# Decoder layer with stick-breaking attention: the order in which the first four value units are computed

**Profile.** How to read it: one execution, slowest core, us unless ns; L and a number is a source line. 1 busy time by engine, 2 the same in 40 slices (tenths; PEclk the granted TensorE clock), 3 DMA queues, 4 the chain that set the end, 5 groups by cost and what they waited for, 6 DMA issues and landing times.

```text
span 331.0 us, 6739 instructions; the slowest of 8 cores (328.1 to 331.0 us)
## 1 busy us (share of the span) xinstructions
PE 316.3 (96%) x2878; PEld 212.5 (64%) x2878; DVE 217.1 (66%) x337; ACT 184.8 (56%) x252; POOL 55.2 (17%) x50
## 2 busy tenths in 40 slices
PE   6499999999999999999999999999999999999991
PEld 2288644854488857588886578547876467775440
DVE  2654555749843764752767876476989987686276
ACT  3544363537635555543575776947689576557221
POOL 2200000002110010120221012122422312231403
PEclk9589999999999999999999999999999999999997
DMA  5999920077730211212322543120344322000003
GB/s 117 298 324 319 320 103 0 2 181 219 192 113 0 72 59 65 63 45 86 99 93 66 132 133 122 62 65 12 110 129 134 129 64 66 2 1 2 0 2 127
DMA packets 11839, 34.17 MB, mean 103 GB/s; under 512 B 1568, under 2 KB 3104, under 8 KB 11808
## 3 DMA queue, kind: packets, MB, share of 16 engines
q1 hardware_dynamic: 11808, 33.73, 34.1%
HBM read 32.68 MB, written 1.05 MB: 102 GB/s over the span
## 4 chain that ended last, share of the span: by engine, by line
PE 92%; DVE 3%; DMA 2%; SPq 1%; POOL 0%; issue 0%; DVEq 0%
PE proj L739 74%; PE arg L787 5%; PE o_acc L816 4%; PE arg L765 4%; DMA raw<-in_w_blocks_dram 2%; PE sums L781 2%; PE arg L852 2%; SPq L637 1%; DVE stats L1240 1%; DVE raw L1236 1%; DVE raw L1250 1%; POOL w_hi L1310 0%; PE proj L852 0%; DVE raw L1278 0%; DVE w_lo L1048 0%
## 5 line engine op out<-in xcount | busy, mean ns | idle before, releaser
L1300 POOL TENSOR_TENSOR wt_lo<-wt,wt_hi 128x640 f16<-128x640 f32 (+11 forms) x24 | 42.4, 1765 | 229.1 <-ACT wt_hi L957 229.1
L739 PE MATMUL proj<-w_hi,xt_hi 128*128 128x256 f16 x256 | 71.6, 280 | 6.2 <-DVE w_lo L1048 6.2
L739 PE MATMUL proj<-w_lo,xt_hi 128*128 128x256 f16 x256 | 71.4, 279 | 0.0
L739 PE MATMUL proj<-w_hi,xt_lo 128*128 128x256 f16 x256 | 71.3, 278 | 0.0
L739 PE MATMUL proj<-xo_hi,w_hi 128*128 128x256 f16 (+1 forms) x192 | 53.3, 277 | 0.0
L739 PE MATMUL proj<-xo_hi,w_lo 128*128 128x256 f16 (+1 forms) x192 | 53.2, 277 | 0.0
L739 PE MATMUL proj<-xo_lo,w_hi 128*128 128x256 f16 (+1 forms) x192 | 53.2, 277 | 0.0
L739 PE MATMUL proj<-xt_hi,w_hi 128*128 128x512 f16 x128 | 48.6, 380 | 0.0
L739 PE MATMUL proj<-xt_lo,w_hi 128*128 128x512 f16 x128 | 48.5, 379 | 0.0
L739 PE MATMUL proj<-xt_hi,w_lo 128*128 128x512 f16 x128 | 48.5, 379 | 0.0
L1048 DVE SCALAR_TENSOR_TENSOR w_lo<-raw,w_hi 128x1024 f16<-128x1024 f32 (+2 forms) x31 | 34.8, 1131 | 6.8 <-POOL w_hi L1310 3.6
(11 more groups left out here) (118 smaller groups left out, 492.5 us busy)
## 6 DMA issues: line engine op xcount, KB each, us to landing
raw<-in_w_blocks_dram SPq DMA_DIRECT2D x20, 512.0 KB, 4.3
raw<-in_x_blocks_dram SPq DMA_DIRECT2D x8, 512.0 KB, 4.7
raw<-in_w_out_dram SPq DMA_DIRECT2D x8, 512.0 KB, 4.1
v_all<-in_x_blocks_dram SPq DMA_DIRECT2D x5, 512.0 KB, 9.0
k_all<-in_w_blocks_dram SPq DMA_DIRECT2D x5, 512.0 KB, 11.2
v_all<-in_w_blocks_dram SPq DMA_DIRECT2D x3, 512.0 KB, 12.8
raw<-in_x_own_dram SPq DMA_DIRECT2D x4, 288.0 KB, 13.5
raw<-in_x_own_rows_dram SPq DMA_DIRECT2D x2, 512.0 KB, 4.7
```

Of the source, the lines that this page charges most:

```text
L739: last = mm(proj[bank(u)][:, cols], lhs, rhs, start=start, stop=stop, skip_group_check=True)
L1300: nc.gpsimd.tensor_tensor(seen(wt_lo[:, n % 2, :], n), seen(wt[:, :], n), seen(wt_hi[:, n % 2, :], n), ALU.subtract).then_inc(wtl_done, 1)
```

**Starting point.**

| what | before |
|---|---|
| time, median of 3 runs | 332.35 us (331.39 to 332.43) |
| the profiled execution's own time | 332.81 us |
| its span on the slowest core (core 1) | 331.0 us |
| TensorE busy | 316.3 us (96%) |
| TensorE's share of the chain that ended last | 92% |
| VectorE / ScalarE / GpSimd busy | 217.1 / 184.8 / 55.2 us |
| mean granted TensorE clock, dies 0 and 1 | 0.981 / 0.986 |
| span, dies 0 and 1 (median of cores) | 329.9 / 328.9 us |

**Task.**

```python
def reference(x, w_in, conv_w, w_out, ln_gain, ln_bias):
    h_res = x                                        # (1, 2048, 1024), one layer
    proj = jnp.einsum('bsd,de->bse', h_res, w_in[layer])
    b_c, c_c, h_c, z_c, q, k, v, z_a = jnp.split(proj, 8, axis=-1)
    conv_out = jax.nn.silu(z_c) * _short_conv(b_c, c_c, h_c, conv_w[layer])
    attn_out = jax.nn.silu(z_a) * _stick_breaking_attention(q, k, v)
    mix = jnp.concatenate([conv_out, attn_out], axis=-1)
    sub = jnp.einsum('bse,ed->bsd', mix, w_out[layer])
    return _layer_norm(DEEPNORM_ALPHA * h_res + sub, ln_gain[layer], ln_bias[layer])
```

**Change tried.** The four value units of the last key tile are computed part by part: chunks 0-1 of all four, then 2-3 of all four, then 4-7. They keep four banks open; units 2 and 3 use the two banks of `arg[0]`. Token blocks 13 and 12 are now loaded in three parts as well, and the 24 leading loads come in the order of the parts. ScalarE makes all high parts; GpSimd makes none.

```diff
+TOP = NKT - 1
+SIDE_BY_SIDE = 4
+FIRST_BLOCKS = range(NTB - SUB, NTB)
 PARTS = [slice(0, 2), slice(2, 4), slice(4, DCH)]
...
     if kind == "v":
         _, g, t, half = unit
         top = t * SUB + SUB - 1 - 2 * half
+        if t == TOP:
+            return [(part.start * PIECES // DCH, [x_loads(top)[i], x_loads(top - 1)[i]] +
+                     [w_loads(G_V, HP * g + j)[i] for j in range(HP)]) for i, part in enumerate(PARTS)]
...
 SPLITS = {
-    -55: [('x', 15, 0), ('w', 6, 1, 0), ('w', 6, 0, 0), ('x', 15, 1), ('w', 6, 0, 1), ('w', 6, 1, 1), ('x', 15, 2), ('w', 6, 0, 2), ('w', 6, 1, 2), ('x', 14, 0), ('x', 14, 1), ('w', 6, 2, 0), ('x', 14, 2), ('w', 6, 3, 0), ('w', 6, 2, 1), ('w', 6, 3, 1), ('w', 6, 2, 2), ('w', 6, 3, 2)],
-    -50: [('x', 12, None), ('x', 13, None)],
+    -55: [('x', 15, 0), ('w', 6, 0, 0), ('w', 6, 1, 0), ('x', 14, 0), ('w', 6, 2, 0), ('w', 6, 3, 0), ('x', 13, 0), ('x', 12, 0), ('x', 15, 1), ('w', 6, 0, 1), ('w', 6, 1, 1), ('x', 14, 1), ('w', 6, 2, 1), ('w', 6, 3, 1), ('x', 13, 1), ('x', 12, 1), ('x', 15, 2), ('w', 6, 0, 2), ('w', 6, 1, 2), ('x', 14, 2), ('w', 6, 2, 2), ('w', 6, 3, 2), ('x', 13, 2), ('x', 12, 2)],
...
+        def bank_of(u):
+
+            if 2 <= u < SIDE_BY_SIDE:
+                return arg[0][:, (u - 2) * BANK:(u - 1) * BANK]
+            return proj[u % 2]
...
-                for s in (1, 0):
+                in_parts = [range(part.start, part.stop) for part in PARTS] if t == TOP else [range(DCH)]
+                for s, chunks in [(s, chunks) for chunks in in_parts for s in (1, 0)]:
                     first = (SUB - 2 - 2 * half + s) * PART
                     tok = slice(first, first + PART)
-                    for d in range(DCH):
+                    for d in chunks:
                         for m, (a, b) in enumerate(((xt_hi, w_hi), (xt_hi, w_lo), (xt_lo, w_hi))):
                             prods.append((slice(s * HW, (s + 1) * HW), a[:, t % X_TILES, d, tok], b[:, slot:slot + HP, d, :],
-                                          d == 0 and m == 0, d == DCH - 1 and m == 2))
+                                          d == 0 and m == 0 and (s == 1 or t != TOP), d == DCH - 1 and m == 2))
...
-                if piece == 0:
-                    if u >= 2:
-
-                        pe.wait_ge(proj_free[bank(u)], taken(u - 2))
+                if piece == 0 and u >= SIDE_BY_SIDE:
+
+                    former = u - SIDE_BY_SIDE if u < SIDE_BY_SIDE + 2 else u - 2
+                    pe.wait_ge(proj_free[bank(u)], taken(former))
...
-            for u in range(NPRE):
+            for part in PARTS:
+
+                for u in range(SIDE_BY_SIDE):
+                    for piece in range(part.start * PIECES // DCH, part.stop * PIECES // DCH):
+                        unit_piece(u, piece)
+            for u in range(SIDE_BY_SIDE, NPRE):
                 for piece in range(PIECES):
...
         def _(act):
             def split_high(i):
-                if on_pool(i):
-                    return
-
                 act.wait_ge(*landed(i))
...
             def split_low(i):
 
-                dve.wait_ge(*high_ready(i))
+                dve.wait_ge(high_done, i + 1)
```

More of the change, by code:

```diff
@@ L212 @@
 LAST_CHUNKS = list(range(CHUNKS + HP, 2 * CHUNKS))
-FIRST_BLOCKS = (NTB - 1, NTB - 2)
+TOP = NKT - 1
+SIDE_BY_SIDE = 4
+FIRST_BLOCKS = range(NTB - SUB, NTB)
 PARTS = [slice(0, 2), slice(2, 4), slice(4, DCH)]
@@ L494, in layer_program @@
         part_loaded = {i: sem(f"part_loaded{i}") for i in range(NL) if RAW_PLACE[i][1] is None}
-        high_done, pool_high_done, split_done = sem("high_done"), sem("pool_high_done"), sem("split_done")
+        high_done, split_done = sem("high_done"), sem("split_done")
         unit_done = sem("unit_done")
@@ L586, in seen_by @@
                                                               STEPS[n][2]:width(n)]
[L588 to L595, removed]
         def split_scale(i):
@@ L738, in unit_piece @@
                         pe.wait_ge(mixl_done, PART_OF_CHUNK[EARLY_CHUNKS[i // 3]] + 1)
-                    last = mm(proj[bank(u)][:, cols], lhs, rhs, start=start, stop=stop, skip_group_check=True)
+                    last = mm(bank_of(u)[:, cols], lhs, rhs, start=start, stop=stop, skip_group_check=True)
                 if piece == PIECES - 1:
@@ L886, in take_unit @@
                 kind = unit[0]
-                src = proj[bank(u)]
+                src = bank_of(u)
                 if kind in "ho":
@@ L1301, in weights_low @@
                                         ALU.subtract).then_inc(wtl_done, 1)
[L1303 to L1311, removed]
             def gate_conv(p):
@@ L1326, in mix @@
                 nc.gpsimd.tensor_tensor(bz[:, p, 0, :], bz[:, p, 0, :], bz[:, p, 1, :], ALU.mult).then_inc(mixed, 1)
[L1328 to L1331, removed]
             for n in range(NS):
                 weights_low(n)
[L1334 to L1337, removed]
                 for p in range(CHUNKS):
```

**Outcome.** The kernel now needs 1.0% less time.

| what | before | after |
|---|---|---|
| ratio of the times, 95% interval | | 0.9895 (0.9853 to 0.9936) |
| comparable runs of the kernel | 331.39 to 332.43 us | 327.98 and 329.12 us |
| span of the slowest core | 331.0 us (core 1) | 326.3 us (core 4) |
| spans of all cores, mean | 329.3 us | 324.6 us |
| mean granted clock, slowest core | 0.978 | 0.997 |

The comparison leaves out executions that are some per cent slower on all cores of a die, which both kernels can have. The kernel is faster by 1.05%, about 3.5 us; the two profiled executions are further apart, 332.81 us before and 327.98 us after. When the whole change was run again it gave 0.9868 (0.9831 to 0.9905).

The account below looks back on a forecast made before the run. TensorE bounds all but the first 20 us. Restart at 10.8 us, 25 half-clock matmuls until 16.2, 155 at full until about 32.7 instead of 36.2: 3.4 us earlier, so 329.0 us, range 326.5 to 331.6.

Parts of the forecast that it names:

- What bounds the kernel: Whole kernel: TensorE, busy 96% of the span and 92% of the chain of waits, bounds it except in the first 20 us.
- nothing behind would take the gain back: Behind the value units: the queue runs ahead of the key units and TensorE stays busy to the tail, keeping the 3.4 us.
- The sum: Four value units, 192 matmuls: they end at about 32.7 us instead of about 36.2 us, called 3.4 us earlier.
- The wait for the sixth load: Before the second unit: load landed at 9.9 us, ScalarE's 0.42 and VectorE's 0.42 after it, so TensorE restarts at 10.8 us.
- The fall of the clock: After TensorE's restart at 10.8 us: 25 matmuls at half clock until 16.2 us, then 155 at full clock.
- the clock never falls: First 20 us: if the granted clock does not drop to half, another 2.6 us is saved.
- No second wait: After the second unit's start: every part asks four times the TensorE work per byte of weights, so the 1.76 us wait goes.
- The pace: Value-unit matmuls start 0.107 us apart at full clock and 0.213 us apart at half.
- The other side: Queue start: sixteen small leading loads hold TensorE at half clock past 20 us, costing about 2 us, 334.5 us; slower, chance 0.07.

**Why the prediction was right, and where its steps were not.**

**The main cause.** The kernel became faster by 1.05% (ratio 0.9895, interval 0.9853 to 0.9936), because TensorE waits less for its loads in the first 23 us. All of the gain lies there: the value units end at 30.18 us instead of 34.95 in the mean of the cores, 4.8 us earlier, and what follows takes 294.2 to 294.6 us on every core of either kernel. Of the 4.8 us, 3.35 are waits for loads (4.51 to 1.16 us) and 1.7 are matmuls at half pace (3.15 to 1.44 us); 0.3 us are lost by a later first matmul. What half pace is left in the kernel after is almost all at the start of four cores and over by 11.2 us; it follows none of the waits between value matmuls, of which the longest is 1.93 us. That four units side by side are what does it was shown from both sides. With two side by side instead of four, and the loads ordered for that, nothing is gained (ratio 1.0007, interval 0.9991 to 1.0024). With GpSimd's high parts put back in the new order, the gain stays whole (0.9858, and 0.9848 in a second run). With ScalarE making all high parts in the old order, 0.17% is gained. No run changed the order of the loads without the order of the units, so these two stand as one cause.

**What bounds the kernel, right.** The prediction said that TensorE sets the pace everywhere but in the first 20 us, and that nothing behind would take the gain back. Eight cores of eight traces bear it out: the time from the last value matmul to the end of the span stays at 294.2 to 294.6 us while that matmul's end moves from 29 to 37 us.

**The sum, near the measured time in part by luck.** The prediction forecast the end of the value units at 32.7 us on the slowest core, from 36.2, so 3.4 us (its terms give 3.5) and 329.0 us in all. Measured are 31.84 us, from 36.70, and about 3.5 us in the kernel's time. Four of its terms were off, and not all the same way. On the slowest core after, the first value matmul starts 1.0 us later than the sum has it, the waits are 1.7 us shorter (1.93 us instead of 3.6), the matmuls at half pace cost 0.6 us less, and the full pace costs 0.4 us more. So the mechanism, less waiting and less half pace in the first 20 us, was right, and the places where they remain were not.

**The wait for the sixth load, wrong.** The prediction kept the landing of the sixth load at 9.9 us and so a wait until 10.8 us before the second unit. On the slowest core after, TensorE went from its first value matmul at 6.95 us without a wait to 19.3 us. The high and the low part of the sixth load were both ready between 7.0 and 8.5 us on the eight cores after, and between 8.7 and 11.0 us before. The 9.9 us had been read from one core; on core 3 of the kernel before, the same wait had ended at 9.11 us. It also varies from one execution to the next: in the old order with ScalarE making all high parts, the sixth load was ready between 7.6 and 9.0 us. The row of a single core was taken for a property of the queue. How much of the earlier landing is due to the new order stays open.

**The fall of the clock, wrong.** It forecast 25 matmuls at half clock behind that wait, until 16.2 us, and named "the clock never falls" only as the way to more gain. The granted clock on the slowest core after is 1.00 in every window from 8 to 32 us. Half pace was there all the same, but in another place: the first 16 value matmuls, until 10.3 us. The granted clock did fall on one other core, to 0.50 from 8 to 11 us, behind a wait of 2.22 us ahead of its first value matmul. Putting filler matmuls into the waits of the kernel before, with order and loads as they were, took the half pace behind the second wait away on seven of eight cores, which saved about 1.9 us of pace and brought the value units' end forward by 1.4 us in the mean. So a long wait can cost twice, and shortening it pays back at both places.

**No second wait, wrong.** It expected none behind the second unit, since every part brings four units' work. On the slowest core that holds for parts 0 and 1; four other cores waited 0.2 to 1.9 us before the third unit, and core 1 waited 1.07 us more in part 1. Part 2 is twice as wide, its loads are twice as large, and the slowest core waited 1.93 us for block 14's, which landed at 19.75 us. When the whole change was run again, one core waited 3.6 us for it, fell to half pace and had a span 3.5 us above its neighbours'.

**The pace, slightly off.** The prediction took 0.107 us per matmul; the two starts that it names are 0.10 us apart, and over a long stretch it is 0.109 us, which is 0.4 us over 192. The Trainium skill, "TensorE: Matmul & The Clock Gate", section "Wait — 56ns, not 53.3ns?", gives the columns divided by 2.4 GHz plus about 2.5 ns at full clock and the columns divided by 1.2 GHz at half; an estimate from it for 256 columns is 109 and 213 ns. The traces agree: starts 0.109 us apart at 1.00, and 0.213 us in the stretch at 0.50.

**The other side.** The prediction's way to a loss was that sixteen small leading loads stretch the slow start of the queue and hold TensorE at half clock past 20 us. It did not come: the first value matmul starts 0.3 us later in the mean (6.65 against 6.36 us), and half pace was over by 11.2 us on every core. (Its 2 us more would be 334.4 us, and not 334.5.)

**What to carry to other kernels.**

Where a matmul engine starts on data that is still arriving, count the matmuls it can do before each load it will wait for, for every stretch of the queue and not for the first ones only: twice the units side by side gave 5.2 us more work against a load that came 2.6 us later. Read landing times from all cores, and from more than one execution, before one is put into a sum. And when a wait of some microseconds goes, look for half-pace matmuls behind it, as they can go with it.

Here each open unit has a bank of its own while the units are interleaved over parts of the width, and the two halves of a bank, which accumulate in turn, have one opening flag for both. The Trainium skill, "PSUM — Partial Sum Buffer", section "Terms", says that a first matmul clears the written bits over the whole bank it writes into; no run here tried a second flag.

**What the runs showed of the hardware.**

- The granted clock can read 1.00 while the matmuls run at half pace. On core 4 after, the ten warm-up matmuls of 512 columns take 4.45 us together, 0.43 us apart, at 1.00, and the value matmuls from 6.95 to 10.12 us are 0.21 us apart, also at 1.00. In these traces the column can't be trusted up to its first change; the spacing of starts tells the pace.
- Whether the pace has risen by the time of the first value matmul depends on the core: in the kernel after, core 5 was at full pace from its first value matmul at 6.74 us, behind a wait of 1.66 us, and core 4 only from 10.47 us, behind a wait of 1.12 us.
- The length of a wait alone does not tell whether the pace falls. On core 3 before, a wait of 1.53 us behind six matmuls at full pace was followed by half pace; on core 3 after, one of 1.92 us at 10.86 us, with about 2.8 us of matmuls ahead of it, was not. With two units side by side a wait of 3.08 us (core 6) was followed by half pace and one of 3.33 us (core 7) was not; a wait of 3.01 us in the new order with GpSimd's high parts was not either.
- The half pace can begin behind the wait: after the 3.6 us of the second run of the change, five matmuls started at full pace before it. In the kernel before, it lasted 2.7 to 5.7 us behind the second wait.
- The 256 KB loads of part 2 took 6.6 to 7.3 us from issue to landing on core 1 before and 8.3 to 10.7 us on core 4 after (medians of the groups; 6.2 to 9.6 us on core 1 after); the one that TensorE waited for took 9.99 us on core 4 after, while the queue as a whole moved 165 to 410 GB/s in windows of 1 us.
